# Encoder layer: tokens placed by residue of four, banks copied out early, softmax denominators handled by pairs of heads, and the feed-forward tail reordered

### What does this kernel compute?

```python
h = rms_norm(x, g1) * (1 + sc1) + sh1
qa, ka, va, qb, kb, vb, ga, gb = split(h @ w_in)      # 8 heads of 64 for each branch
# branch a: query t attends t + j*dil, |j| <= 64, for dil in (1, 4, 16): "near", "mid", "far";
#           the three are mixed by their softmax denominators (one joint softmax); rope on 16 dims
# branch b: 2-D neighbourhood attention, 8 x 16 window on a 32 x 64 grid, with a bias
merged = sigmoid(ga) * (ya @ w_a) + sigmoid(gb) * (yb @ w_b)
x = x + gt1 * rms_norm(merged @ w_out, g2)
u = (rms_norm(x, g3) * (1 + sc2) + sh2) @ w_up        # 2 x 2816 columns
u = w0 * u[t-1] + w1 * u[t] + w2 * u[t+1] + cb        # depthwise
x = x + gt2 * rms_norm((gelu(gate) * val) @ w_down, g4)
```

### Which lines change?

A token's position is now (p, i) with residue RES[p] = 4*(p%4) + p//4, so that the four positions of one bank share a residue of four. A mid unit of branch a then writes one bank, with one matmul and not four. The groups of a head are reordered (far 0, 1; mid of banks 0, 1; near; far 2, mid of bank 2; far 3, mid of bank 3), and each bank is copied out as soon as its last group is done. A copy goes in two parts of 64 partitions: denominators of two heads into one tile `den`, numerators into `num`; Ln, Exp and the multiplication then run on 128 partitions once per pair of heads. In the convolution the neighbours lie elsewhere, so that the taps are cut into eight instructions. Of the down-projection's weights 16 row blocks come early and the others in two loads; one row norm is moved forward, the barrier behind it is gone.

```diff
+RES = tuple(4 * (p % 4) + p // 4 for p in range(16))
...
-            units4.append(((2, c * 4 + k), (c * 128 + i0, ((512, 4), (1, n))), 4 * n, (256 + i0 - 32 * k + 16, ((64, 4), (1, n))),
-                           [(b, n * b, n, (c * 128 + i0, ((1, n),))) for b in range(4)]))
-    return [units16[i:i + 4] for i in range(0, 16, 4)] + [units1[i:i + 2] for i in range(0, 16, 2)] + [units4[i:i + 2] for i in range(0, 16, 2)]
+            units.append((2, b * 4 + k, b * 4 + k, (b * 512 + i0, ((128, 4), (1, n))), 4 * n, (256 + i0 - 32 * k + 16, ((64, 4), (1, n))),
+                          [(b, 0, 4 * n, (i0, ((128, 4), (1, n))))]))
+        mid.append([units[0:2], units[2:4]])
+    return far[0:2] + mid[0] + mid[1] + [near[i:i + 2] for i in range(0, 16, 2)] + far[2:3] + mid[2] + far[3:4] + mid[3]
...
+RDEN_AT = ((4, 5, 6, 7), (1, 3, 5, 7))
-DN0 = 14
-HALVES = ((0, 896), (896, 2048))
+DN0 = 16
+NEXT_LN = [(q,) for q in range(10)] + [(10, 11)] + [(q + 1,) for q in range(11, 15)] + [()]
+HALVES = ((0, ((1536, 2), (1, 512))), (512, ((1, 1024),)))
...
+            if s and mixer == 0 and r < 8 and b < 6:
+                pe.wait_ge(s_y1, s * 16 - (0, 2, 1)[b // 2])
...
+        half = den[den_slot(s, mixer, hp)][:, k % 2 * 1024:k % 2 * 1024 + 1024]
-            act.activation(out=d, in_=sums[e][64 - 64 * e:128 - 64 * e, lo:hi], func=AF.Ln).then_inc(s_ln, 1)
+            act.activation(out=half, in_=half, func=AF.Ln).then_inc(s_ln, 1)
...
-        for b in range(4):
-            dve.tensor_copy(out=sums[h % 2][:, b * 512:(b + 1) * 512], in_=bank(b)).then_inc(s_free[b], 1)
+        dve.wait_ge(s_pv, group_index(s, mixer, h * NG[mixer] + DONE[mixer][b]))
+        one = s == 0 or mixer == 1
+        if p >= 2 - one:
+            dve.wait_ge(s_att, p - 1 + one)
+        for t, p0 in ((d, 64 - 64 * e), (n_, 64 * e)):
+            if mixer == 0:
+                out, in_ = tap(t, S, b, [(128, 4), (512, 4), (4, 32)], 64 * e, 64), bankap(b, 0, [(128, 4), (32, 4), (1, 32)], p0, 64)
+            else:
+                out, in_ = t[64 * e:64 * e + 64, b * 512:(b + 1) * 512], bank(b, 0, 512, p0, 64)
+            i = dve.tensor_copy(out=out, in_=in_)
+        i.then_inc(s_free[b], 1)
...
+        dve.tensor_tensor(out=att[mixer][:, hp * S:(hp + 1) * S], in0=num[hp % 2][:], in1=den[den_slot(s, mixer, hp)][:], op=ALU.mult).then_inc(s_att, 1)
...
         dve.wait_ge(s_ctr, 4 * u + 2 * half + 2)
+        tap_on(w2, 1536, 1920, 128)
+        tap_on(w2, 1920, 2047, 1)
+        tap_on(w2, 0, 512, 512)
+        tap_on(w0, 512, 1536, 0).then_inc(s_right, 1)
+        dve.wait_ge(s_right, 6 * u + 3 * half + 1)
+        tap_on(w0, 1, 128, 1920)
+        tap_on(w0, 128, 512, 1536)
+        tap_on(w0, 1536, 2048, 1024).then_inc(s_right, 1)
+        tap_on(w2, 512, 1536, 1024).then_inc(s_right, 1)
...
-        pool.wait_ge(s_gT, 2 * (s * 22 + 22))
-        pool.dma_start(out=wdn1[:], in_=wdn_d.ap()[:, DN0 * D:22 * D]).then_inc(s_wdn1, 16)
+        for k0, k1_, done in ((DN0, DN0 + 4, 21), (DN0 + 4, 22, 22)):
+            if done == 22:
+                pool_times(pool, u)
+            pool.wait_ge(s_gT, 2 * (s * 22 + done))
+            pool.dma_start(out=wdn1[:, (k0 - DN0) * D:(k1_ - DN0) * D], in_=wdn_d.ap()[:, k0 * D:k1_ * D]).then_inc(s_wdn1, 16)
...
-            n += 1
-            barrier(pe, "pe", n)
```

More of the change, by code:

```diff
@@ L102, in a_groups @@
 def a_groups():
-    units16, units1, units4 = [], [], []
-    for r in range(16):
-        units16.append(((0, r), (r * 128, ((1, 128),)), 128, (512, ((1, 128),)), [(r // 4, 0, 128, ((r % 4) * 128, ((1, 128),)))]))
+    far, near, mid = [], [], []
+    for b in range(4):
+        far.append([(0, p, RES[p], (p * 128, ((1, 128),)), 128, (512, ((1, 128),)), [(b, 0, 128, (p % 4 * 128, ((1, 128),)))])
+                    for p in range(4 * b, 4 * b + 4)])
     for m in range(16):
@@ L111, in a_groups @@
         n = i1 - i0
-        units1.append(((1, m), (i0, ((128, 16), (1, n))), 16 * n, (i0 - 8 * m + 4, ((16, 16), (1, n))),
-                       [(b, 4 * n * b, 4 * n, (i0, ((128, 4), (1, n)))) for b in range(4)]))
-    for c in range(4):
+        near.append((1, m, m, (i0, ((128, 16), (1, n))), 16 * n, (i0 - 8 * m + 4, ((16, 16), (1, n))),
+                     [(b, 4 * n * b, 4 * n, (i0, ((128, 4), (1, n)))) for b in range(4)]))
+    for b in range(4):
+        units = []
         for k in range(4):
@@ L135, in b_groups @@
             nq = (c1 - c0) * nr
-            groups.append([((0, cb * 4 + kb), (c0 * 32 + r0, ((32, c1 - c0), (1, nr))), nq, (B_AT[B_KIND[cb], B_KIND[kb]], ((1, nq),)), pieces)])
+            groups.append([(0, cb * 4 + kb, cb * 4 + kb, (c0 * 32 + r0, ((32, c1 - c0), (1, nr))), nq, (B_AT[B_KIND[cb], B_KIND[kb]], ((1, nq),)), pieces)])
     return groups
@@ L142 @@
 NG = (len(GROUPS[0]), len(GROUPS[1]))
+DONE = [[max(i for i, g in enumerate(groups) if any(piece[0] == b for unit in g for piece in unit[6])) + 1 for b in range(4)] for groups in GROUPS]
+FIRST = [min(i for i, g in enumerate(GROUPS[1]) if g[0][0] == order) for order in range(3)]
+RDEN_AT = ((4, 5, 6, 7), (1, 3, 5, 7))
 LOOK = 3
 NEXP = 6
-DN0 = 14
-HALVES = ((0, 896), (896, 2048))
+DN0 = 16
+NEXT_LN = [(q,) for q in range(10)] + [(10, 11)] + [(q + 1,) for q in range(11, 15)] + [()]
+HALVES = ((0, ((1536, 2), (1, 512))), (512, ((1, 1024),)))
 PROJ_BANKS = (6, 7, 2, 3, 4, 5, 0, 1)
@@ L308, in build @@
     v4 = [at("v_mid%d" % i, 151552 + 6144 * i, [128, 16 * 192], BF16) for i in range(2)]
-    sums = [at("sums%d" % i, 163840 + 8192 * i, [128, S], F32) for i in range(2)]
-    rden = at("rden", 180224, [128, S], F32)
+    num = [at("num%d" % i, 163840 + 8192 * i, [128, S], F32) for i in range(2)]
+    den = [at("den", 180224, [128, S], F32), at("den_b", 57344, [128, S], F32)]
     tabs = [at("table%d" % i, 188416 + 6144 * i, [128, NTB], BF16) for i in range(2)]
@@ L337, in build @@
     wup = [at("w_up%d" % i, 32768 + 4096 * i, [128, 2048], BF16) for i in range(3)]
-    g2t = at("g2", 45056, [128, D], F32)
-    wdn0 = at("w_down0", 49152, [128, DN0 * D], BF16)
+    g2t = at("g2", 180224, [128, D], F32)
+    wdn0 = at("w_down0", 45056, [128, DN0 * D], BF16)
     gT = at("gT", 77824, [128, 22 * S], BF16)
@@ L503, in pe_scores @@
             pe.wait_ge(s_tab[h % 2], 16 * (s * 4 + h // 2 + 1))
-        if mixer == 1 and e == 0 and i in (4, 12):
-            pe.wait_ge(s_kc, (s * 4 + hp) * 2 + i // 8 + 1)
+        if mixer == 1 and e == 0 and i in FIRST[1:]:
+            pe.wait_ge(s_kc, (s * 4 + hp) * 2 + 3 - FIRST.index(i))
         col = 0
-        for (order, block), queries, nq, (m0, mdims), pieces in GROUPS[mixer][i]:
+        for order, block, _, queries, nq, (m0, mdims), pieces in GROUPS[mixer][i]:
             keys = (kt[hp], k1[hp % 2], k4[hp % 2])[order]
@@ L520, in pe_weighted @@
             pe.wait_ge(s_vb[hp], 16 * (s + 1))
-        if mixer == 1 and e == 0 and i in (0, 4, 12):
-            pe.wait_ge(s_va[(i + 4) // 8][hp % 2], (64 if i == 12 else 16) * (s * 2 + hp // 2 + 1))
+        if mixer == 1 and e == 0 and i in FIRST:
+            order = FIRST.index(i)
+            pe.wait_ge(s_va[order][hp % 2], (16, 16, 64)[order] * (s * 2 + hp // 2 + 1))
         ex = expb[group_index(s, mixer, n) % NEXP]
         col = 0
-        for (order, block), queries, nq, mask, pieces in GROUPS[mixer][i]:
+        for order, _, block, queries, nq, mask, pieces in GROUPS[mixer][i]:
             v = (v16[hp % 2], v1[hp % 2], v4[hp % 2])[order] if mixer else vb
@@ L619, in pe_ffn @@
                     if u:
-                        pe.wait_ge(s_right, 4 * (u - 1) + 2 * half + c + 1)
+                        pe.wait_ge(s_right, 6 * (u - 1) + 3 * half + 2 * c + 1)
                     for tcn in (2 * c, 2 * c + 1):
@@ L648, in pe_ffn @@
             i.then_inc(s_dn, 1)
-            if s + 1 < NSEQ:
-                pe_ln(pe, s + 1, 0, q)
+            for nq in NEXT_LN[q] if s + 1 < NSEQ else ():
+                pe_ln(pe, s + 1, 0, nq)
     def pe_program(pe):
@@ L733, in act_exp, with den_slot, act_rden @@
             act.wait_ge(s_pv, gi - NEXP + 1)
-        col = sum(u[2] for u in GROUPS[mixer][n % NG[mixer]])
+        col = sum(u[4] for u in GROUPS[mixer][n % NG[mixer]])
         act.activation(out=expb[gi % NEXP][:, 0:col], in_=bank(b, 0, col), func=AF.Exp, scale=0.125).then_inc(s_free[b], 1)
[L737 to L741, removed]
-        if k < 2:
[L743 to L746, removed]
-            act.activation(out=d, in_=sums[e][64 - 64 * e:128 - 64 * e, lo:hi], func=AF.Ln).then_inc(s_ln, 1)
-        else:
-            act.wait_ge(s_ln, 2 * u + k - 1)
-            act.activation(out=d, in_=d, func=AF.Exp, scale=-1.0).then_inc(s_rden, 1)
+    def den_slot(s, mixer, hp):
+        return hp % 2 if s and mixer == 0 else 0
+    def act_rden(act, s, mixer, hp, k):
+        p = (s * 2 + mixer) * 4 + hp
+        half = den[den_slot(s, mixer, hp)][:, k % 2 * 1024:k % 2 * 1024 + 1024]
+        if k < 2:
+            for e in range(2):
```

(86 more changed lines are left out.)

36 lines of the change are left out of this document (17 added, 19 removed).

### What did one profiled run look like?

One profiled execution on the slowest core, in us unless ns is written; L12 is line 12 of the kernel. 1 busy time (PEld: TensorE's weight loads), 2 busy tenths in 40 slices (PEclk: granted clock), 3 DMA queues, 4 the chain that ended last, 5 costly groups with the idle time before them and its releaser, 6 DMA issues.

```text
span 3692.9 us, 57593 instructions; the slowest of 8 cores (3673.6 to 3692.9 us)
## 1 busy us (share of the span) xinstructions
PE 3201.0 (87%) x20364; PEld 1649.9 (45%) x20364; DVE 1844.9 (50%) x2073; ACT 1748.2 (47%) x2610; POOL 530.0 (14%) x319
## 2 busy tenths in 40 slices
PE   1767889998998999878998999899887899799998
PEld 1334475443443444447543444344445744344443
DVE  3424323566775542533466677553343355677732
ACT  3237175554443324728455454332653845454411
POOL 0100030001432010012000233101002100043310
PEclk9989999998999999989999999899998999899999
DMA  8873356122422554154422242356215441224132
GB/s 186 211 191 86 73 126 130 63 80 63 75 41 59 148 161 110 51 111 98 110 79 80 48 78 41 86 160 171 68 40 132 93 120 58 80 35 80 29 109 97
DMA packets 180996, 356.20 MB, mean 96 GB/s; under 512 B 110688, under 2 KB 123504, under 8 KB 174448
## 3 DMA queue, kind: packets, MB, share of 16 engines
q1 hardware_dynamic: 161568, 241.61, 22.2%
q0 software_dynamic: 18576, 109.78, 16.9%
q10 hardware_dynamic: 576, 1.12, 0.1%
HBM read 377.45 MB, written 76.40 MB: 123 GB/s over the span
## 4 chain that ended last, share of the span: by engine, by line
PE 70%; DMA 8%; DVE 7%; issue 5%; ACT 5%; SPq 3%; POOL 0%; DVEq 0%; ACTq 0%; POOLq 0%
PE ps L623 24%; PE ps L646 10%; PE ps L597 8%; PE ps L493 7%; PE ps L533 5%; PE ps L575 4%; PE ps L509 4%; PE ps L590 4%; PE ps L511 3%; ACT exp L735 2%; PE ps L480 2%; DMA w_down<-w_down 1%; DMA v_rows<-v_rows_b 1%; DVE sums L985 1%; DMA w_ada<-w_ada 1%
## 5 line engine op out<-in xcount | busy, mean ns | idle before, releaser
L623 PE MATMUL ps<-hT,w_up 128*128 128x512 bf16 x4224 | 918.2, 381 | 5.8 <-ACTq L402 4.9
L623 PEld LDWEIGHTS ps<-hT,w_up 128*128 128x128 bf16 x4224 | 414.2, 98 | 509.1 <-issue 15.7
L735 ACT ACTIVATE exp<-ps 128x448 bf16<-128x448 f32 (+7 forms) x864 | 416.2, 523 | 241.1 <-PE ps L511 213.1
L646 PE MATMUL ps<-w_down,gT 128*128 128x512 bf16 x1860 | 419.3, 387 | 32.8 <-DMA w_down<-w_down 32.8
L597 PE MATMUL ps<-hT,w_gate 128*128 128x512 bf16 x1536 | 353.6, 383 | 26.3 <-DVE sig L1071 17.8
L985 DVE COPY sums<-ps 128x512 f32<-128x512 f32 x192 | 119.2, 683 | 503.1 <-PE ps L533 503.1
L1147 POOL TENSOR_TENSOR gT<-t_gate,t_val 128x896 bf16<-128x896 f32 (+1 forms) x132 | 308.6, 2353 | 398.7 <-DVE t_gate L1105 366.5
L493 PE MATMUL ps<-hT,w_qk 128*128 128x512 bf16 x1536 | 337.4, 382 | 17.3 <-DVE v_rows_b L946 13.2
L646 PEld LDWEIGHTS ps<-w_down,gT 128*128 128x128 bf16 x1860 | 183.8, 100 | 255.2 <-issue 50.6
L779 ACT ACTIVATE squares<-ps 128x1024 bf16<-128x1024 f32 x96 | 98.2, 1023 | 417.6 <-PE ps L646 313.1
L829 ACT ACTIVATE t_gate<-ps,spt 128x1024 f32<-128x1024 f32 x132 | 158.8, 1204 | 249.7 <-POOL gT L1147 162.0
(11 more groups left out here) (179 smaller groups left out, 4473.9 us busy)
## 6 DMA issues: line engine op xcount, KB each, us to landing
w_up<-w_up POOLq DMA_DIRECT2D x66, 512.0 KB, 5.2
x_merge<-x SPq DMA_DIRECT2D x48, 512.0 KB, 4.3
x<-x_merge SPq DMA_DIRECT2D x48, 512.0 KB, 2.6
x<-x SPq DMA_DIRECT2D x48, 512.0 KB, 3.6
y<-x SPq DMA_DIRECT2D x48, 512.0 KB, 5.2
table<-tab SPq DMA_DIRECT2D x24, 741.0 KB, 4.7
x_next<-x SPq DMA_DIRECT2D x32, 512.0 KB, 4.6
w_qk<-w_qkv POOLq DMA_DIRECT2D x6, 2048.0 KB, 15.0
```

The lines of the kernel that those rows point to most:

```text
L623: i = pe.matmul(bank(4 * half + tcn), lhsT=wup[u % 3][:, half * 1024 + k * 128:half * 1024 + k * 128 + 128], rhs=hT[:, k * S + tcn * 512:k ...
L646: i = pe.matmul(bank(2 * (q % 3) + hf), lhsT=gT[:, k * S + q * 128:k * S + q * 128 + 128], rhs=w, start=(k == 0), stop=(k == 21))
L735: act.activation(out=expb[gi % NEXP][:, 0:col], in_=bank(b, 0, col), func=AF.Exp, scale=0.125).then_inc(s_free[b], 1)
```

### How long did it take before?

| what | value |
|---|---|
| time, median of 3 runs | 3704.74 us (3704.51 to 3708.92) |
| the profiled execution: its time; span of the slowest core | 3694.45 us; 3692.9 us |
| busy: TensorE; VectorE; ScalarE; GpSimd | 87%; 50%; 47%; 14% |
| mean granted clock of TensorE, share of full speed | 0.962 |
| L623, matmul of the up-projection, 512 columns | 4224, busy 918.2 us |
| L747, Ln of denominators, 64x1024 | 96, mean 1051 ns |
| L750, Exp of denominators, 64x1024 | 96, mean 1051 ns |
| L985, copy of a bank, 128x512 | 192, mean 683 ns |
| L1147, gelu times value on GpSimd | 132, mean 2353 ns |

### What did the forecast say?

The prediction took TensorE to bound most of the span. Its terms, -50 - 15 - 25 - 13 + 15 + 5, summed to -83 us, near 3622; likeliest 3625 us, between 3575 and 3675.

### Did it help?

Change in run time: -1.6%.

The change made the kernel faster: 3643.57 us (median; 3640.68 to 3644.87) against 3704.62 us for the kernel before, a ratio of 0.9835 (95% interval 0.9818 to 0.9852), about 61 us. The profiled execution took 3640.68 us.

The account below looks back on a forecast made before the run.

Parts of the forecast that it names:

- Branch a, -50 us, and +15 us for its start: Dilated attention: wide matmuls, paired denominator steps and early copies save 50 us; mid values, loaded last but needed early, cost 15.
- the price of the wide matmuls, up to 60 us: Dilated attention, mid values: 1536 short matmuls take 103 us, 384 wide ones about 40, so up to 60 us go.
- The premise that the other engines wait for TensorE: Over most of the kernel's span, TensorE was taken as what the other engines wait for.
- ScalarE, named as close behind: Dilated attention: ScalarE, with 20 exponentials and four 1.05 us denominator steps per head, loses half the latter by pairing.
- Branch b, -15 us: Neighbourhood attention, where heads also wait for copies: 15 us saved.
- VectorE's copies double, but it is half idle there: Attention: the doubled copies were taken to fit into VectorE's idle time; no separate cost was given.
- Down-projection, -25 us: The 32.8 us wait for w_down should nearly vanish; the next sequence's row norms give back some: 25 us saved.
- Barrier, -13 us: Between sequences: without the closing barrier the value projection need not wait from 1351.98 to 1358.67, twice: 13 us saved.
- Convolution, +5 us: Eight vector instructions per half instead of five, about 0.4 us more, mostly hidden by 1.00 us slack: 5 us cost.
- the way to a slower kernel that was named: Vector instructions pace 66 convolution steps (+40 us), doubled copies cancel attention's gain: near 3725 us; chance of slower 0.05.

### Why was the prediction right, and which of its terms were not?

The forecast was 3625 us (3575 to 3675) from a sum of -83 us; measured were 3643.57 us, about 61 us less than before. Direction and range held. The gain came from branch a's attention (31.5 us of three sequences, median over the cores) and from the start of the next sequence (18 us), and the forecast expected both; of the 40 us that it counted for branch b's attention and the down-projection, 4 came.

**The main cause of the gain** is that ScalarE's denominator work is halved by handling two heads at once. With the steps put back to one set per head, and all else kept, branch a's attention went from 344.5 to 379.9 us, past the 376.0 us of the kernel before. (The kernel then took 1.0085 of the time before instead of 0.9835; 62.1 us of that come from branch b, where ScalarE then waits for the copies of every head, so the total says more than the pairing is worth.) The reason is that in the kernel before TensorE waited for ScalarE in every head of branch a. Two successive heads of the second sequence, before and after (the stretch, its us, then busy us and count of TensorE, weight loads, VectorE, ScalarE and GpSimd, then the granted clock, the DMA share and GB/s):

```profile
1696.20:1711.50 15.30, 13.38 (x244) 11.92 (x242) 4.77 (x5) 14.05 (x26) 0.04 (x1) 1.00 0.01 3
1711.50:1727.80 16.30, 13.52 (x244) 11.90 (x242) 5.81 (x6) 14.80 (x25) 9.90 (x3) 1.00 0.96 214
```

```profile
1677.40:1689.90 12.50, 12.50 (x195) 11.84 (x193) 5.50 (x9) 11.38 (x21) 0.00 (x0) 1.00 0.01 3
1689.90:1704.80 14.90, 13.39 (x195) 11.74 (x193) 8.21 (x10) 14.04 (x25) 7.90 (x3) 1.00 0.73 167
```

Before, TensorE stood still for 1.9 and 2.8 us of a head, 0.6 us of it for copies and the rest mostly for exponentials. After, it waits 1.5 us, for exponentials, in a head with denominator steps; in a head without them it has no gap in 12.50 us and sets the pace itself: the 9600 score columns of a head pass through it three times (scores, mask, values), which at the up-projection's 0.42 ns a column is an estimate of 12.2 us. Over the kernel its waits for exponentials fell from 82.9 to 42.3 us. The early copies took away its waits for copies in branch a as well (11.5 us over the three sequences before, none after); what they would give without the pairing, no run shows.

A step on 128 partitions takes as long as one on 64 (1053 ns each), so a pair costs what a head did. The Trainium skill, in "VectorE: DVE Perf Modes", section "The TRN2 errata — SBUF-src ops pay a fixed extra latency per instruction", gives ScalarE, from buffer memory (SBUF) to buffer memory, 224 cycles plus one per element of the free dimension, with no partitions in it; for 1024 elements at its 1.2 GHz that is an estimate of 1040 ns, and the trace agrees (1053 ns).

Term by term:

- *Branch a, -50 us, and +15 us for its start:* right in size (-35 against -31.5), wrong in its share, so that the agreement is in part luck. The step that failed is the price of the wide matmuls, up to 60 us: it set the busy time of 1536 short ones (103 us) against the rate of the up-projection's 512-column matmuls (about 40 us). But the short ones have the same columns in all, so that this rate gives them no more than 40 us either; the busy time of the wide ones was 101.8 us; and with the mid units split into four again a head that TensorE paces went from 12.5 to 12.7 us, at most about 5 us over 24 heads (an estimate). The stage grew by 16.9 us all the same, most of it in heads in which TensorE stood still in a wait that the profile puts down to nothing; that cause stays open. The premise that the other engines wait for TensorE did not hold here before the change; ScalarE, named as close behind, made TensorE wait, and its halved steps, which had no price of their own, made the gain. The two gains do not add, since whichever engine is longer sets the pace of a head. The start cost what was forecast: TensorE's waits for mid keys, mid and far values rose from 19.7 to 35.0 us.
- *Branch b, -15 us:* failed; 9.0 us came, and on core 0 all in the first sequence (142.2 to 129.1 us), while the other two went from 99.3 and 98.5 to 100.5 and 99.8; what the first one gained by was not traced. The step "VectorE's copies double, but it is half idle there" took them at the 683 ns of the kernel before; here they also put the queries into token order and take 1.07 us. Sixteen copies, a multiplication and a wait for the steps fill 26.4 us for two heads on VectorE. With copies that leave out that reordering a copy takes 0.69 us and the stage falls from 328.5 to 293.2 us. With the denominator steps of branch b moved later in the head, VectorE's wait for them grew (from 5.3 to 7.9 us at the longest) and the stage rose to 365.4 us. The copies write 32-bit values 16 bytes apart; the Trainium skill, in "Advanced Engine Details and Errata", section "SBUF Cachelines", says that an access which meets a new 16-byte line each time is penalised. The run with plain copies agrees (1.07 against 0.69 us); both kinds of copy read the bank in order, so only the writing differs.
- *Down-projection, -25 us:* failed; it took 4.9 us more. The wait for weights went as forecast (32.8 to 6.1 us), but the waits for the next sequence's row norms took it back (108.4 to 134.2 us). The forecast had named the norms and left 8 us for them; it missed that two norms behind one tile wait for each other (11.02 us), after which TensorE ran at half clock (0.50 granted from 1283.5 to 1291 us). With one norm per tile the stage took 505.4 us instead of 533.1, while 6.2 us came back between the sequences; the kernel took 0.9800 of the time before, with an interval (0.9762 to 0.9839) that overlaps that of the changed kernel (0.9818 to 0.9852). The last sequence, which has no norms, is the control within the trace: there the stage fell from 163.2 to 154.3 us (median of the cores).
- *Barrier, -13 us:* right, and somewhat more: 14.1 us between the sequences, and about 4 us in the two value projections that follow, which ran at a granted clock of 0.91 to 0.96 before and of 1.00 after. No run puts the barrier alone back.
- *Convolution, +5 us:* right that it hides: 0.38 us more per half, after which 0.36 of the 1.00 us of slack is left; the stage took 916.2 us after 917.8.

Of the way to a slower kernel that was named, the first part (vector instructions that pace the convolution) did not come, since that slack held; the second, doubled copies that undo attention's gain, was near: with the banks copied only at the head's end the kernel took 1.0289 of the time before.

### What carries over to other kernels?

Before pricing fewer matmuls by their busy time, look whether TensorE stands still in that stage, and for whom: in branch a it waited for ScalarE in every head, and halving ScalarE's denominator steps counted most; it now sets the pace of every second head, where only less work for TensorE would help. Where two halves of a tile are computed alike, gathering them on all partitions halves the instructions, but the copies that gather must be early and contiguous. A wait that is taken away uncovers the next one: here the row norms of the next sequence stood behind the weights, and only a change of their order brought the down-projection below its time before (505.4 against 528.2 us).

### What was not expected of the hardware?

A copy of 512 values per partition from the accumulator banks took 0.69 us plain and 1.07 us when the values were put 16 bytes apart. The key copies of branch b changed in the same way, from runs of four 16-bit values to single values 8 bytes apart, and went from 688 to 1309 ns (48 of each); neither the change's description nor the forecast names them. The stage that holds them did not grow in the second and third sequence (55.4 us each, before and after). After the waits in the down-projection (1193.5 to 1199.5 us) the granted clock was 0.50 of full speed (1.2 GHz), and a tile of 44 matmuls that began so took 11.96 us; at full clock (2.4 GHz) it took 9.66. The changed kernel runs branch b at a mean granted clock of 0.87 where the one before had 0.98, with TensorE busy for 78.5 instead of 72.4 us:

```profile
1443.30:1542.60 99.30, 72.43 (x577) 44.88 (x576) 42.09 (x35) 82.01 (x157) 1.05 (x2) 0.98 0.30 79
```

```profile
1422.40:1524.90 102.50, 78.47 (x576) 49.99 (x575) 70.45 (x64) 67.96 (x141) 1.05 (x2) 0.87 0.30 76
```

(Columns: the stretch of the second sequence, its us, busy us and count of TensorE, weight loads, VectorE, ScalarE, GpSimd, then the clock, the DMA share and GB/s; before, then after.) On this core the heads there now take from 9 to 16 us, and TensorE's longest wait for an exponential is 3.2 us, where it was 1.3.
